# All four expert choices ahead of the row dots, in an eight-core transformer block

### What is the reference?

```python
def peer_ffn(h, w_query, keys_1, keys_2, expert_down, expert_up):
    ...
        q = (xt @ w_query).reshape(PEER_BLOCK, PEER_HEADS, PEER_QDIM)      # 8 heads x 256
        s1 = jnp.einsum('phd,hkd->phk', q[..., :PEER_HALF], keys_1)        # 128 keys each
        s2 = jnp.einsum('phd,hkd->phk', q[..., PEER_HALF:], keys_2)
        v1, i1 = lax.top_k(s1, PEER_TOPK)                                  # 16 of 128
        v2, i2 = lax.top_k(s2, PEER_TOPK)
        cand = (v1[..., :, None] + v2[..., None, :]).reshape(...)
        top_s, pos = lax.top_k(cand, PEER_TOPK)                            # 16 of 256
        expert_idx = jnp.take_along_axis(cand_idx, pos, axis=-1)           # of 16384 experts
        gate = jax.nn.softmax(top_s, axis=-1)
        u = expert_down[expert_idx]                                        # rows of 1024 f32
        act = jax.nn.gelu(jnp.einsum('pd,phkd->phk', xt, u), approximate=False)
        vv = expert_up[expert_idx]
        return jnp.einsum('phk,phkd->pd', (gate * act), vv)
```

### Which lines change?

The choices of all four pairs stand ahead of the first dot. GpSimd asks for 8 downs, 8 ups, 1 down and 5 ups meanwhile; then 7 downs as their buffers come free, and from row 16 on each down is followed by an up, which lags 4 rows at first and 12 at the end. The second half of the query weights is loaded by the last part of `mixers`, as soon as the projection weights in the same buffer are used. ScalarE's order follows that of the choices.

```diff
 # mixers, SyncE, behind the loads of out_w and query_w
+            for n, used_up in ((1, proj_used[1]), (0, proj_used[0])):
+                sp.wait_ge(used_up, 1)
+                sp.dma_start(late[:, n], late_query[n]).then_inc(late_query_in[n], 16)
 # mixers, TensorE, project()
+                if at == KD // 2 - 1 and part < 2:
+                    ins.then_inc(proj_used[part], 1)
 # finish
-    LAG = 6
-    CHOOSE_AT = {1: G, 2: 4 * G, 3: 6 * G}
+    RESUME = DOWN_RING + 2 * G - 1
+
+    def ups_behind(n):
+        if n < EIGHT - 1:
+            return 0
+        if n < RESUME:
+            return EIGHT if n < DOWN_RING - 1 else UP_RING
+        return n + 1 - (RESUME - UP_RING + (2 * UP_RING - 1 - RESUME) * (n - RESUME) // (SLOTS - 1 - RESUME))
 # finish, SyncE
-            for n in (0, 1):
-                sp.dma_start(query_w[1][:, 4 * n:4 * n + 4], w_query[n]).then_inc(query_in[2 + n], 16)
 # finish, GpSimd
-            for n in range(SLOTS + LAG):
+            m = 0
+            for n in range(SLOTS + 1):
                 if n < SLOTS:
...
                     pool.indirect_dma_start(down_slot(n), None, down_dram, rows(n)).then_inc(down_in[n % DOWN_RING], 16)
-                m = n - LAG
-                if m >= 0:
+                while m < (max(m, ups_behind(n)) if n < SLOTS else SLOTS):
                     if m >= UP_RING:
                         pool.wait_ge(up_used, m - UP_RING + 1)
                     pool.indirect_dma_start(up_slot(m), None, up_dram, rows(m)).then_inc(up_in[m % UP_RING], 16)
+                    m += 1
 # finish, ScalarE
             queries(2)
-            queries(3)
             exps(1)
             scores(2)
+            queries(3)
+            exps(2)
+            scores(3)
+            exps(3)
             for g in range(SLOTS // G):
-                if g == CHOOSE_AT[2] // G - 1:
-                    exps(2)
-                    scores(3)
-                if g == CHOOSE_AT[3] // G - 1:
-                    exps(3)
                 act.wait_ge(dotted, G * g + G)
 # finish, VectorE
-            choose(0)
+            for p in range(PAIRS):
+                choose(p)
...
             for n in range(SLOTS):
-                for p in range(1, PAIRS):
-                    if n == CHOOSE_AT[p]:
-                        choose(p)
                 dot(n)
```

More of the change, by code:

```diff
@@ L142, in mixers @@
 def mixers(nc, ps, x_dram, gain_dram, h_full, h_hi, h_lo, h_tail, w, w_small, consts, to_load, resets_dram,
-           bias_dram, valid_dram, b_merge, norm_dram, rows_dram, own_dram, ident, ones, o_a, o_b, gates, late, proj_dram, for_finish):
+           bias_dram, valid_dram, b_merge, norm_dram, rows_dram, own_dram, ident, ones, o_a, o_b, gates, late, proj_dram, for_finish, late_query, late_query_in):
     HW = 64
@@ L252, in mixers @@
         proj_in = [sem(f"proj_in{n}") for n in range(3)]
+        proj_used = [sem(f"proj_used{n}") for n in range(2)]
         merge_bias_in = sem("merge_bias_in")
@@ L1347, with finish @@
 TOP = 16
-def finish(nc, ps, late, out_w, query_first, out_in, query_in, gates, x_dram, gain_dram, gain_cols_dram, ident, w_query, keys_dram, iota_dram,
+def finish(nc, ps, late, out_w, query_first, out_in, query_in, gates, x_dram, gain_dram, gain_cols_dram, ident, keys_dram, iota_dram,
            place_dram, half_dram, down_dram, up_dram, out_dram):
@@ L1427, in finish @@
         consts = sem("consts")
-        query_in = query_in + [sem(f"query_in{n}") for n in (2, 3)]
         keys_in = sem("keys_in")
@@ L1817, in build @@
         ps = ctx.enter_context(nc.psum_tensor("ps", [P, 8, TOK], F32))
-        out_in, query_in = ([ctx.enter_context(nc.semaphore(f"{name}_in{n}")) for n in range(2)] for name in ("out", "query"))
+        out_in, query_in = ([ctx.enter_context(nc.semaphore(f"{name}_in{n}")) for n in range(of)] for name, of in (("out", 2), ("query", 4)))
         with ExitStack() as mix:
@@ L1827, in build @@
                    dram["resets"], dram["bias"], dram["valid"], dram["b_merge"], dram["b_norm"], rows_dram, own_dram, ident, ones, o_a, o_b, gates, late, dram["w_proj"],
-                   ((out_w, dram["w_out"], out_in), (query_w, dram["w_query"][0], query_in)))
+                   ((out_w, dram["w_out"], out_in), (query_w, dram["w_query"][0], query_in)), dram["w_query"][1], query_in[2:])
         finish(nc, ps, late, out_w, query_w, out_in, query_in, gates, dram["x_rows"], dram["norm_ffn"], dram["gain_cols"], ident,
-               dram["w_query"][1], dram["keys"], dram["iota16"], dram["place_of"], dram["of_half"], dram["down"], dram["up"], out)
+               dram["keys"], dram["iota16"], dram["place_of"], dram["of_half"], dram["down"], dram["up"], out)
 A_W, B_W = 512, 1024
```

### What did one profiled run look like?

One profiled execution on the slowest core, in us unless ns is written; L12 is line 12 of the kernel. 1 busy time (PEld: TensorE's weight loads), 2 busy tenths in 40 slices (PEclk: granted clock), 3 DMA queues, 4 the chain that ended last, 5 costly groups with the idle time before them and its releaser, 6 DMA issues. The chain is left out here.

```text
span 669.2 us, 9059 instructions; the slowest of 8 cores (648.8 to 669.2 us)
## 1 busy us (share of the span) xinstructions
PE 472.9 (71%) x3440; PEld 296.8 (44%) x3440; DVE 339.2 (51%) x805; ACT 166.5 (25%) x306; POOL 243.6 (36%) x231
## 2 busy tenths in 40 slices
PE   4796288899898999896899987955370507417455
PEld 1363167567686677664666654632110102001011
DVE  3864755356565656572253322174863757325342
ACT  3445412134424442444323211210101010000000
POOL 1422915104331233121204000056383727866750
PEclk9796679799899999999899999996585758656678
DMA  8624443531701261039203049979799879999994
GB/s 257 197 88 113 129 172 113 181 134 42 242 10 56 71 214 51 15 117 300 88 2 118 8 147 319 291 236 322 253 301 359 268 250 297 330 333 326 329 370 163
DMA packets 30842, 127.34 MB, mean 190 GB/s; under 512 B 4408, under 2 KB 5176, under 8 KB 27088
## 3 DMA queue, kind: packets, MB, share of 16 engines
q0 software_dynamic: 18432, 67.12, 30.2%
q1 hardware_dynamic: 12368, 59.65, 28.2%
HBM read 126.47 MB, written 0.28 MB: 189 GB/s over the span
## 5 line engine op out<-in xcount | busy, mean ns | idle before, releaser
L97 POOL TENSOR_TENSOR w_lo<-late,w_hi 128x1024 fp32r<-128x1024 f32 x24 | 57.0, 2382 | 146.5 <-ACT w_hi L91 146.5
L1492 POOL DMA_INDIRECT query_w<-in_down,pf_index x57 | 59.3, 1040 | 94.5 <-DVE pf_rest L1708 48.2
L1565 PE MATMUL ps<-out_w,pf_spread 128*64 128x512 f32 x160 | 51.6, 794 | 56.7 <-DVE pf_spread L1751 33.1
L53 PE MATMUL ps<-h_lo,w_hi 128*128 128x512 f32 x160 | 75.8, 474 | 20.2 <-ACT mb_x L505 8.8
L1740 DVE SCALAR_TENSOR_TENSOR pf_product<-query_w,pf_h_rows 128x1024 f32<-128x1024 f32 x57 | 68.8, 1235 | 38.3 <-DMA query_w<-in_down,pf_index 21.8
L1565 PE MATMUL ps<-pf_up_rest,pf_spread 128*64 128x512 f32 x96 | 34.3, 853 | 48.8 <-issue 22.1
L55 PE MATMUL ps<-h_hi,w_hi 128*128 128x512 f32 x160 | 65.8, 411 | 0.0
L54 PE MATMUL ps<-h_hi,w_lo 128*128 128x512 f32 x160 | 65.7, 411 | 0.0
L1565 PEld LDWEIGHTS ps<-out_w,pf_spread 128*64 128x64 f32 x160 | 13.4, 176 | 93.2 <-issue 51.9
L53 PEld LDWEIGHTS ps<-h_lo,w_hi 128*128 128x128 f32 x160 | 31.8, 199 | 38.1 <-issue 20.2
L1497 POOL DMA_INDIRECT out_w<-in_up,pf_index x40 | 41.0, 1025 | 14.5 <-issue 10.0
(11 more groups left out here) (267 smaller groups left out, 897.2 us busy)
## 6 DMA issues: line engine op xcount, KB each, us to landing
late<-in_w_small SPq DMA_DIRECT2D x18, 1024.0 KB, 6.4
late<-in_w_kv SPq DMA_DIRECT2D x24, 512.0 KB, 10.5
late<-in_w_proj SPq DMA_DIRECT2D x3, 2048.0 KB, 12.9
out_w<-in_w_out SPq DMA_DIRECT2D x2, 2048.0 KB, 12.8
query_w<-in_w_query SPq DMA_DIRECT2D x2, 2048.0 KB, 25.3
late<-in_w_query SPq DMA_DIRECT2D x2, 2048.0 KB, 17.1
mb_x<-in_xT SPq DMA_DIRECT2D x4, 512.0 KB, 7.4
late<-rows_dram SPq DMA_DIRECT2D x8, 256.0 KB, 11.2
```

The source lines that it names most:

```text
L53: pe.matmul(out, w_hi, x_lo, start=first, stop=False)
L97: pool.tensor_tensor(self.part(self.lo, m), self.part(self.raw, m), self.part(self.hi, m).bitcast(F32), ALU.subtract).then_inc(self.lo_mad ...
L1492: pool.indirect_dma_start(down_slot(n), None, down_dram, rows(n)).then_inc(down_in[n % DOWN_RING], 16)
L1565: ins = pe.matmul(ps[halves[half], bank, part], x, weights[:, columns[half]][:, part], start=first, stop=last)
```

### How long did it take before?

| | |
|---|---|
| time, median of 3 runs | 670.18 us (668.41 to 674.21) |
| profiled execution: its time, its span | 671.0 us, 669.2 us (slowest core; the others from 648.8 us) |
| busy share: PE, VectorE, ScalarE, GpSimd | 71%, 51%, 25%, 36% |
| first down row asked for at | 441.1 us |
| last up row asked for at | 644.6 us |
| GpSimd waits for a dot of VectorE | 11.8, 9.5 and 10.7 us, ahead of 477.9, 518.7 and 549.6 us |
| row traffic (software queue) | 67.12 MB |

### Did it help?

Slower: a run takes 4.4% more time than it did.

The changed kernel takes 706.93 us (700.48 to 717.45) against 672.19 us; the ratio is 1.0444, with a 95% interval of 1.0348 to 1.0539: slower by about 30 us. Ratios compare undisturbed executions alone and medians are over all of them, so two medians can differ by a few us more or less than their ratio says.

A forecast was written before the change was run, and what follows sets the result against it. Row transfer was taken as the bound: after a gap until about 498 us, 106 rows take 168.5 us, landing at about 666.5; a 5 us tail gives span 671.5, time about 672 us, 8 times in 10 between 660 and 685.

The forecast's parts named there:

- The kernel is bound by the transfer of the rows, 1.59 us each: From 441 us, the transfer of 128 chosen rows of 0.52 MB each sets the pace: 203 us in all.
- The 106 rows behind the gap: Rows left after the DMA engines' idle gap: 106 x 1.59 = 168.5 us, the last landing at about 666.5.
- The early query weights remove a wait under 1 us and are not on this path: Loading the query weights earlier was to remove a wait under 1 us, off the path that sets the time.
- Three more choices under traffic cost 39 us and 10 more: VectorE before the first dot: 39 us without traffic, 10 us added for traffic over about half; dots start near 497.
- Some 21 us of idle in place of 15.5, which costs 5 us: DMA engines idle from 477, when 22 rows have drained, to about 498, replacing 15.5 us of scattered losses.
- The 15.5 us: Transfer time lost in the kernel before, all in the stretch with the choices; the change gathers it into one gap.
- The tail takes 5 us instead of 9.5: After the last row lands, only one or two ups remain to be summed: 5 us instead of 9.5.
- The stated way to slower: Each of the three choices keeps the loaded 22 us, dots start at 514, time about 690 us; slower by over 1%: 0.30.

### Why was the prediction wrong?

The prediction said 672 us, within 1% of before, with 660 to 685 as the range; the kernel takes 706.93 us. The main cause is two losses that add up. With all four choices ahead of the first dot, the DMA engines run out of rows and stand still: with the load of the query weights put back, this leaves a kernel 2.6%, about 17 us, over the one before (medians 694.72 and 675.73 us). With the query weights' second half loaded in the mixers, small constants that VectorE needs first keep it waiting 15.3 to 19.1 us in place of 6.3 to 6.9: the move of the load alone costs 1.6%, about 11 us (medians 685.27 and 675.73 us). Together that is 4.2%; the whole change costs 4.4%.

- **"The kernel is bound by the transfer of the rows, 1.59 us each" held.** The 106 rows behind the gap were given 168.5 us; on the slowest core the DMA engines were busy 0.96 of the 175 us from 519 to 694, 168 us, and 2 us more until the end.
- **"The early query weights remove a wait under 1 us and are not on this path": this step failed first.** Only the wait that the move removes was looked at, not what stands behind the load in the same queue. Seven small loads follow it, and VectorE's first add waits for the last of them: 6.9 us before, 19.1 us after, on the slowest cores. With the move alone all eight cores wait 15.3 to 19.1 us. The Trainium skill, DMA: Bandwidth & Descriptors, section "Queues, rings and completion order", says that each DMA engine consumes the descriptors of a ring in order; the trace agrees, a load of 32 KB behind 4 MB landed 16.7 us after its request, where ahead of them it took 4.8 us.
- **"Three more choices under traffic cost 39 us and 10 more": the size was off, both ways.** Traffic alone does not stretch a choice. Already the first choice of the kernel before, read as nearly free of row traffic, had rows asked for from its middle on (441.1 us; the DMA engines 0.87 busy from 445 to 448) and took 13.1 us. In the profiled execution of after the choice of pair 1 took 12.9 to 13.0 us on four cores and 27.0 to 30.6 us on the four others, with the DMA engines equally busy (0.97 or more from 460 to 487 on cores 3 and 4). The last two took 12.7 to 12.8 us everywhere. So the dots began 47 us after the first request on core 5 and 61 on core 2, the slowest, not 56.
- **"Some 21 us of idle in place of 15.5, which costs 5 us": this step failed, and it is the larger term.** The gap was right in kind: 25 us on the slowest core, 13 us on core 5. But it was taken as the only idle time, with the rows drained 35 us after the first request. On the slowest core the DMA engines lost some 33 us of transfer time up to 640 in place of 15.5, so this costs 17 us and not 5: 24 in the gap, 4 while the first rows start, 5 behind the gap.
- **The restart, most of those last 5 us, was left out.** From 519 to 529 the engines are 0.60 busy on the slowest core, 4 us lost. GpSimd asks for its first five rows there 2.0 to 2.3 us apart, more than the 1.59 that one takes, while VectorE ends a dot every 1.15 us. On core 3 the requests behind the second come 1.2 us apart; why the cores differ stays open.
- **The 15.5 us were those of one core, and not of most.** In the kernel before, GpSimd's waits for a dot were 2.5, 3.1 and 7.0 us on core 3, and the rows under way covered them: its DMA engines were at least 0.96 busy in every stretch from 463 to 640. So on such cores there was little to win back, and on the cores with a short choice the time from the first row to the last add was 213.1 to 218.3 us before and is 226.3 to 230.3 after. With the long choice it was 224.0 and 232.1 us and is 241.2 to 247.4.
- **"The tail takes 5 us instead of 9.5": this term was mis-sized.** From the last landing it is 5 us (699.1 to 704.3), and one up is left to sum, as said. But the 9.5 us were counted from the point where the engines' busy share, added up from 640 on, ends. Counted so, after has 0.84 of 64 us, which ends at 694, and a tail of 10 us: the last row lands 5 us behind that point, as the share is 0.21 in the last 10 us. No gain came of it.
- **The order of the requests, which the sum gave no cost, was rightly taken as harmless.** Alone it gives 675.78 against 675.73 us.

The stated way to slower, three choices at 22 us each and 690 us, had the gap right in kind. It is not how it came: on the slowest core one choice was long, at 27 us, the other two took 12.7 us each, and the late constants came on top.

That the gap is the cause of the larger loss follows from its size. With three choices ahead in place of four and the load put back, GpSimd waits 22.9 us instead of 35.6 for the first dot on the slowest core, and the kernel takes 682.03 instead of 694.72 us. On cores where the choice of pair 1 was short the gap is then gone (on core 1 the DMA engines are at least 0.91 busy), and the time from first row to last add is 210.2 to 217.8 us, as in the kernel before. On the slowest core, with a choice of 27.2 us, a gap of 17 us is left, and the kernel stays 1.2% over the one before.

### What carries over to other kernels?

Work put ahead of the first consumer of a ring of buffers is free only as long as the requests already made last: here 22 buffers x 1.59 us = 35 us of transfer, enough for two more choices of 12.9 us and not for three, nor for two when one of them takes 27. Price it by that cover, on the slow kind of core as well as on the fast one. And when a large load is moved earlier, list what stands behind it in the same queue: here a 32 KB constant that the next stage needs first landed 16.7 us after its request behind 4 MB, and 4.8 us after it ahead of them.

### What was not expected of the hardware?

The same choice, about 50 small VectorE instructions, takes 12.9 us on some cores and 27 to 31 us on others of the same execution, at the same row traffic. In the profiled execution of after the long ones are cores 0 to 3 (27.2, 30.6, 27.0, 29.3 us); with the load put back they are cores 4 to 7 (27.0, 29.3, 27.2, 30.6 us), and with three choices ahead cores 4 to 7 again (27.1, 29.3, 27.2, 30.6 us). So in these three executions it goes by the die, in either die, and with nearly the same durations. In the kernel before, the choice of pair 1 is long on cores 5 and 7 alone (22.0 and 23.4 us), and that of pair 2 on cores 4 to 7 (19.8 to 25.7 us).

The excess sits in a few waits of 1 to 7 us, which the profile mostly puts down to no instruction of this core ("remote", "issue"). The long ones all run beside row traffic; the last two choices of after and of the kernel with the load put back take 12.7 to 12.8 us on every core. The cause was not tried and stays open. The Trainium skill, Runtime: NRT & Kernel Launch, section "Instruction fetch mechanics", has an engine's instructions fetched by DMA ahead of use, a cost that it calls mostly hidden. In this trace the instruction queues moved one packet of 8 KB during the long choice on core 2 and one during the short choice on core 5, so the packets do not tell the two kinds apart, and no run tests fetching.
